# Reordering the staging and output steps of a dilated attention loop on three engines

### What is the reference?

```python
DILATED_PATTERNS = ((128, 1), (512, 4), (2048, 16))

def dilated_attention(q, k, v):
    outs, lses = [], []
    for window, dil in DILATED_PATTERNS:
        # to_sub gathers positions of one residue class mod dil
        o, lse = banded_causal_attention(to_sub(q), to_sub(k), to_sub(v), window // dil)
        ...
    w = jax.nn.softmax(jnp.stack(lses, axis=0), axis=0)
    return jnp.einsum('pbsh,pbshd->bshd', w, jnp.stack(outs, axis=0))

# in banded_causal_attention, blocks of 128 queries against 256 keys:
    m = jnp.max(s, axis=-1, keepdims=True)
    p = jnp.exp(s - m)
    denom = jnp.sum(p, axis=-1, keepdims=True)
    o = jnp.einsum('nbhqk,nbkhd->nbqhd', p / denom, vb.astype(jnp.float32))
    lse = (m + jnp.log(denom))[..., 0].transpose(0, 1, 3, 2)
# after it
        o_c = rms_norm(o_c.astype(x.dtype).reshape(B, S, SWA_WIDTH), swa_norm[l])
```

### What does the change do?

Three loops are reordered; no instruction is added or removed. GpSimd copies the keys of turn j + 1 behind `weigh` and `join` in the double turns too, and ahead of `make_diagonal` in the single turns. ScalarE copies the queries of turn j + 1, not j + 2, in iteration j. VectorE takes the outputs behind the third maximum and `find_low`, not ahead of them.

```diff
@@ -1411,15 +1411,13 @@
                 pool.tensor_scalar(diagonal[:, i % 2, :], idf[:, :], ss[:, i % 2, :], None, ALU.mult).then_inc(diagonal_ready, 1)
 
             for j in range(TILES_0 - 1, TURNS + 4):
-                if j + 1 < FIRST_1:
-                    stage(j + 1)
                 if TILES_0 <= j - 2 < TURNS:
                     weigh(j - 2)
                     join(j - 2)
+                if j + 1 < TURNS:
+                    stage(j + 1)
                 if FIRST_1 <= j - 3 < TURNS:
                     make_diagonal(j - 3)
-                if FIRST_1 <= j + 1 < TURNS:
-                    stage(j + 1)
                 if TILES_0 <= j - 1 < TURNS:
                     log_weights(j - 1)
 
@@ -1497,8 +1495,8 @@
                     weights(j - 1)
                 if j < TILES_0:
                     take_values(j)
-                if TILES_0 <= j + 2 < FIRST_1:
-                    stage_queries(j + 2)
+                if TILES_0 <= j + 1 < FIRST_1:
+                    stage_queries(j + 1)
                 if FIRST_1 <= j - 2 < TURNS:
                     norm(j - 2)
 
@@ -1588,12 +1586,12 @@
                     normalise(j - 2)
                 if 0 <= j - 1 < TURNS:
                     turned_even(j - 1, 2)
-                if FIRST_1 <= j - 4:
-                    take_outputs(j - 4)
                 if j < TURNS:
                     maxima(j, 2)
                 if TILES_0 <= j - 1 < TURNS:
                     find_low(j - 1)
+                if FIRST_1 <= j - 4:
+                    take_outputs(j - 4)
                 if 0 <= j - 1 < TURNS:
                     take_sums(j - 1)
```

### Where does the old version spend its time?

How to read it: one execution, slowest core, us unless ns; L and a number is a source line. 1 busy time by engine, 2 the same in 40 slices (tenths; PEclk the granted TensorE clock), 3 DMA queues, 4 the chain that set the end, 5 groups by cost and what they waited for, 6 DMA issues and landing times.

```text
span 2632.7 us, 32946 instructions
## 1 busy us (share of the span) xinstructions
PE 2482.2 (94%) x12224; PEld 2003.0 (76%) x12224; DVE 1582.7 (60%) x2166; ACT 1074.8 (41%) x1847; POOL 735.1 (28%) x648
## 2 busy tenths in 40 slices
PE   7999999999799996995999999899989999989995
PEld 5777777777578775874888888788868888878884
DVE  7554447774355674455777777445577877763435
ACT  6434353332146553213444444225444444432422
POOL 4111103331003770323333333012044534310103
PEclk9999989999899998997999999999999999999997
DMA  4232224442513325364212122365413222225472
GB/s 160 97 111 93 94 87 156 143 148 72 191 59 127 103 71 212 108 228 180 88 72 93 76 88 85 140 211 201 163 73 131 102 88 81 86 83 175 146 242 109
DMA packets 147199, 327.27 MB, mean 124 GB/s; under 512 B 12624, under 2 KB 54624, under 8 KB 139104
## 3 DMA queue, kind: packets, MB, share of 16 engines
q1 hardware_dynamic: 147040, 325.17, 35.4%
HBM read 231.55 MB, written 93.57 MB: 123 GB/s over the span
## 4 chain that ended last, share of the span: by engine, by line
PE 46%; DVE 3%; ACT 1%; DMA 1%; issue 1%; POOL 1%; SPq 0%; DVEq 0%; ACTq 0%; POOLq 0%
PE ff_bank L2035 16%; PE ff_bank L2037 15%; PE ff_bank L2036 15%; DVE ff_y L2618 1%; POOL ffn_rstd L2362 1%; DMA ff_b_raw<-h_t 1%; DVE ff_x2d L2649 1%; DVE ffn_rstd L2645 1%; DMA ff_a_raw<-a_t 0%; ACT ff_y L2457 0%; ACT ff_b_hi L2420 0%; DVE ff_x2d L2640 0%; DVE ff_a_lo L2632 0%; ACT ff_e L2448 0%; ACT ff_ring L2438 0%
## 5 line engine op out<-in xcount | busy, mean ns | idle before, releaser
L2035 PE MATMUL ff_bank<-ff_b_hi,ff_ring 128*128 128x512 f32 x1232 | 483.5, 392 | 37.3 <-DVE ff_ring L2580 15.8
L2036 PE MATMUL ff_bank<-ff_b_lo,ff_ring 128*128 128x512 f32 x1232 | 482.0, 391 | 0.0
L2037 PE MATMUL ff_bank<-ff_b_hi,ff_ring 128*128 128x512 f32 x1232 | 482.0, 391 | 0.0
L66 PE MATMUL ip_bank<-ip_x_hi,ip_w_hi 128*128 128x512 f32 x736 | 309.1, 420 | 19.4 <-DVE ip_x_lo L701 16.2
L2035 PEld LDWEIGHTS ff_bank<-ff_b_hi,ff_ring 128*128 128x128 f32 x1232 | 233.1, 189 | 90.4 <-issue 31.7
L67 PE MATMUL ip_bank<-ip_x_lo,ip_w_hi 128*128 128x512 f32 x736 | 298.8, 406 | 0.0
L68 PE MATMUL ip_bank<-ip_x_hi,ip_w_lo 128*128 128x512 f32 x736 | 297.4, 404 | 0.0
L2035 PE MATMUL ff_bank<-ff_a_hi,ff_w_hi 128*128 128x512 f32 x704 | 276.6, 393 | 15.5 <-DVE ff_a_lo L2632 15.4
L2618 DVE SCALAR_TENSOR_TENSOR ff_y<-ff_u,ff_conv_all,ff_y 128x1024 f32<-128x1024 f32 x176 | 240.2, 1365 | 62.8 <-ACT ff_y L2457 59.3
L2036 PE MATMUL ff_bank<-ff_a_lo,ff_w_hi 128*128 128x512 f32 x704 | 275.7, 392 | 0.0
L2037 PE MATMUL ff_bank<-ff_a_hi,ff_w_lo 128*128 128x512 f32 x704 | 275.4, 391 | 0.0
(11 more groups left out here) (244 smaller groups left out, 4402.2 us busy)
## 6 DMA issues: line engine op xcount, KB each, us to landing
ff_raw<-in_slabs SPq DMA_DIRECT2D x44, 1024.0 KB, 4.8
ff_a_raw<-a_t SPq DMA_DIRECT2D x88, 512.0 KB, 4.1
proj_t<-ip_staged SPq DMA_DIRECT2D x92, 256.0 KB, 2.7
a_t<-ff_y SPq DMA_DIRECT2D x44, 512.0 KB, 2.7
ff_w_raw<-in_w_down SPq DMA_DIRECT2D x88, 256.0 KB, 2.7
rp_tables<-in_rope SPq DMA_DIRECT2D x24, 512.0 KB, 4.5
ip_w_raw<-in_w_in SPq DMA_DIRECT2D x23, 512.0 KB, 4.1
at_qkv<-proj_t SPq DMA_DIRECT2D x12, 768.0 KB, 12.1
```

The lines of the kernel that those rows point to most:

```text
L66: pe.matmul(out, w_hi[k], x_hi[k], start=(k == 0), stop=False)
L2035: pe.matmul(out, w_hi, x_hi, start=first, stop=False, skip_group_check=resumed)
L2036: pe.matmul(out, w_hi, x_lo, start=False, stop=False, skip_group_check=resumed)
L2037: return pe.matmul(out, w_lo, x_hi, start=False, stop=last, skip_group_check=resumed)
```

### How long did it take before?

| | before |
|---|---|
| median of 3 runs | 2632.0 us (2628.8 to 2634.46) |
| the profiled execution's own time | 2634.46 us |
| its span in the profile | 2632.7 us |
| PE busy | 2482.2 us (94%) |
| DVE / ACT / POOL busy | 1582.7 / 1074.8 / 735.1 us |
| granted TensorE clock, mean | 0.963 |

### What was predicted before the run?

The prediction took TensorE to bound the stretch and added 14 us for queries, 11 us for outputs and zero for GpSimd: +25 us, so 2657 us, range 2645 to 2666, with a 0.92 chance of slower.

### Did it help?

The kernel now needs 1.3% more time.

| | before | after |
|---|---|---|
| median of the timed runs | 2631.95 us (2628.8 to 2634.46) | 2667.99 us (2661.72 to 2672.11) |
| ratio, 95% interval | | 1.0132 (1.0111 to 1.0152) |
| span of the profiled execution | 2632.7 us | 2671.1 us |
| PE busy in it | 2482.2 us | 2499.3 us |
| granted TensorE clock, mean | 0.963 | 0.958 |

The kernel became slower by 36 us, by the interval 29 to 40. The first scores of the attention started 1.4 us earlier than in the trace before, and the last transposed output 32.0 us later (1037.9 against 1005.9 us). So the attention holds 33.4 of the 38.4 us between the two spans. The other 5.0 us lie in stages that the change doesn't touch.

A forecast was written before the change was run, and what follows sets the result against it.

The forecast's parts named there:

- TensorE bounds the stretch: Where the change acts, TensorE is busy without gaps; earlier results elsewhere gain nothing, and an operand coming late is added in full.
- The queries: At double-turn starts, TensorE waits for ScalarE's query copy, losing about 1.7 to 1.8 us in each of 8 turns: 14 us.
- The outputs: VectorE's output copy, behind the third maximum and the low, comes 0.9 us late for TensorE in 12 single turns: 11 us.
- GpSimd: zero: GpSimd's key copies still end over 1 us before their turn, and the diagonal, 3 us later, just meets its use: zero.
- The other side: Waits overlap slack hidden by modelled matmul ends; third maximum, up to 0.6 us earlier, shortens the probabilities loop: 2626 us; faster 0.03.

### Why was the prediction right in its places and wrong in its sum?

The change made the kernel 36 us slower (29 to 40). The prediction was 25 us slower, 2657 us with a range of 2645 to 2666, so the measured 2668 us lies outside. The main cause is that ScalarE's query copy for a double turn (a turn of two blocks) now keeps TensorE from starting that turn for 1.75 us, and that this idle time also drops TensorE to half clock (0.50, 1.2 GHz, instead of 1.00, 2.4 GHz) for a part of the turn that follows, which costs another 1.55 us: the double turn went from 6.97 to 10.27 us. With the copy put back alone the kernel took 2646.0 us instead of 2668.0, against 2634.5 for the kernel before.

- **TensorE bounds the stretch, so a late operand is paid in full.** Right, but not the whole price. Before, TensorE was busy in all of 76.08 us of ten single turns and in 49.09 of 49.99 us of seven double turns. Each wait that the change added lengthened its turn by the wait or more.
- **The queries: a wait of 1.7 to 1.8 us in each of 8 double turns, 14 us.** Right as a wait: from start to start it is 1.4 us in the first of them, 1.6 in the second and 1.75 in the six others, 13.6 us in all. In one of them the copy ends at 854.90 and TensorE starts at 855.00.
- **What the step left out: what the clock does after the wait.** This is where the sum failed. The prediction added a late operand at the length of its wait and counted the rest of the turn at the speed of the trace before, where the clock was 1.00; the slowdown behind the wait was put at nothing. After a wait the clock fell to 0.50 in seven of the eight double turns, 17 to 23, once TensorE had begun again; only the first wait, with an idle time of 1.27 us, left it at 1.00. The last double turn, which has the slowed stretch and no wait at its end, grew by 1.5 us. The rows of one turn say nearly the same: the half microseconds from 855.5 to 859.5 had clocks of 0.93, six times 0.50, and 0.65, so 0.5 x (0.07 + 3.0 + 0.35) = 1.7 us of work lost by the clock. With 14 extra products put into each wait (the true scores overwrite them), so that TensorE didn't idle, the clock stayed at 1.00, the seven turns took 59.29 us instead of 70.09, 10.8 us less, and the kernel 2653.4 us, though it did more work. This separates the clock from contention with the copies, which ran at the same place in the turn.
- **The Trainium skill on this.** "TensorE: Matmul & The Clock Gate", section "HAM oscillation — how this bites in real kernels", tells of a loop whose wait for operands in each iteration throws the clock back each time, and counts half of the slowed time as lost. This trace agrees on the return in each round, in seven double turns of eight, and nearly on the half: 3.4 us of lower clock cost 1.55 us. It differs on the wait that is enough: the loop on the page waits about 3 to 5 us in a round, and here 1.47 and 1.59 us of idle time sufficed; the measurement decides. The prediction had named neither that rule nor the clock.
- **The outputs: 0.9 us late in 12 single turns, 11 us.** Right. The single turn went from 7.61 to 8.46 us, and 12 x 0.85 = 10 us. The output copy ends at 946.33 and the product that waits for it starts at 946.48. With this copy put back alone the single turn was 7.61 us again and the kernel took 2658.0 us. The view shows 0.67 us of the 0.85 as idle time, the rest lying under a modelled matmul end. The mean clock of these turns stayed at 1.00, so here the wait was the whole price.
- **GpSimd: zero.** Right. Its reordering alone took 2631.9 us, ratio 0.9990 (0.9977 to 1.0003). There the key copies ended 1.6 us before their turn, and the later diagonal 0.77 us before its use.
- **The other side, slack hidden in modelled matmul ends and an earlier third maximum that shortens the loop.** Neither showed. The modelled ends hid about 0.17 us of each wait in the view, but the turns grew by the whole wait. VectorE's maximum of the third group of scores in a single turn now starts 0.05 us after its scores end (944.82 against 944.77) instead of 0.55 us, yet no turn became shorter; between 900 and 1006 us the only wait of TensorE that the view lists is the one for the output copy, none for the probabilities.

The measured terms: 13.6 us of query waits, 10.8 us of half clock and 10.2 us of output waits make 34.6; 1.2 us by which turn 18 of the traced execution before was longer than its neighbours, and which the changed kernel doesn't show, takes them to 33.4, as read between the traces over the attention. The remaining 5.0 us between the two traced spans lie outside the changed code. Executions of the unchanged kernel differed by up to 14 us (2625.25 to 2639.64), so these 5.0 us are not explained further, and their cause stays open.

### What carries over to other kernels?

When an operand is fetched ahead for the engine that sets the pace, count back from the moment it is wanted: here the copy that stood last in ScalarE's turn came 1.75 us too late for the first instruction of the next. Don't price a wait that a change puts on TensorE in a loop at its length alone before you have looked in the windows view at the granted clock behind it: here a 1.75 us wait cost 3.30 us, and a 0.85 us wait only itself. Of two orders of steps on a side engine, try first the one that hands TensorE its next operand sooner: with the output copy ahead of the third maximum, a single turn took 7.61 us instead of 8.46.

### What did the runs show of the hardware?

The clock didn't fall while TensorE idled (1.00 from 853.30 to 855.00) but about 0.9 us after it had resumed, and the slowed part ran until about 859.3 us though TensorE was busy throughout it. Which idle time brings the fall wasn't the same in every execution: the first wait, 1.27 us idle in the changed kernel, left the clock at 1.00, while 1.26 us at the same place in the trace with the output copy put back was followed by 0.50 (a mean of 0.83 over that turn). Idle times of 0.67 us in the single turns left it at 1.00. And 112 useless products of 128x256 made the changed kernel faster, from 2668.0 to 2653.4 us in separate sets of runs, ratios to before 1.0132 and 1.0071.
